# Two fused transformer layers: column-wise modulation weights, keys and values in two halves, sums on VectorE, throwaway products in TensorE's waits

## The chip, the cores and the metric
One core of a Trainium2 chip runs the whole program. The metric is the device time of one execution in microseconds. Everything is float32; a float32 product appears in the profile as two instructions (so "x64" is 32 products).

## What is computed
A first layer on 256 tokens (width 1024), with 256 context tokens that give keys and values only, then a second layer. Cut to what the change touches:

```
sh1, sc1, gt1, sh2, sc2, gt2 = split(silu(c) @ w_mod + b_mod)       # the same for c_ctx
hx = rms_norm(x, norm1_g) * (1 + sc1) + sh1                          # hc: the same for ctx
qx, kx, vx, bx, cx, ux = in_proj(hx, w_in);  _, kc, vc, ... = in_proj(hc, w_in)
x = x + gt1 * merge_out(attention(qx, [kc, kx], [vc, vx]), bx * conv(cx * ux))
hx2 = rms_norm(x, norm2_g) * (1 + sc2) + sh2
x = x + gt2 * moe(hx2)        # 4 groups x 8 experts, 2 of 32 per token; silu(h @ gate) * (h @ up) @ down
x = rms_norm(x, final_g)
# second layer: h = [meta tokens; x]; retention and stick-breaking heads from rmsnorm(h) @ w_in_2, then swiglu
```

w_mod is 1024 x 6144: the first two of its six parts (shift and scale 1, 2048 columns) are needed before anything else, the other four only after the attention.

## The kernel before
Each engine has one instruction stream in the order of the code; semaphores connect them. The first layer's weights come as chunks of 2 MB through a ring of slots 0, 1, 2, 3 and 5 (keys and values, 1 MB, have a buffer of their own, w_kv). The list `order` (L290) is SP's queue: (kind, number, slot). SP waits for the slot's previous user and issues, strictly in this order, so that a wait holds up all loads behind it. Kinds: W_A, four chunks of the first two parts of w_mod, each two of the eight rows that a partition holds, all 2048 columns; W_B, eight chunks of the other four parts, one row (4096 columns) each; W_KV, W_Q, W_GB, W_GC, W_U, column blocks of w_in.

TensorE: `modulate_A(k)` (L1820) and `modulate_B(k)` (L1827) multiply a chunk by the 32 columns of condT (silu of c and c_ctx), in four column groups of the array, and add one to `mod_psum` each (A: 1 to 4, B: 5 to 12). After the fourth A chunk ScalarE copies the sums (modA), TensorE turns them (bank 2), VectorE makes `mods` from them (L1033 to L1040), and then applies them to the context tokens (L1043), ScalarE to the x tokens (L693). `project` (L1862) then makes keys and values of the four blocks of 128 tokens. Then come B chunks 0 and 1, Q of blocks 2 and 3, B chunk 2, `conv_blocks` for gb, the turning of queries and keys, gc, the scores of two head pairs, B 3 and 4, u, B 5, 6 and 7, and the attention. VectorE in the meantime normalises and rotates queries and keys block by block (L1048 to L1076, the power on POOL), copies their turned form (L1082, L1083: `qkT_ready`), and goes on with the softmax.

Routing: after the logits (L2021) VectorE finds group and experts, TensorE counts places (L2025, L2026: `rank_psum`), then three `residual` calls (L2012: identity products that put x into the banks of the sum) follow, and the loop over experts. One `expert` (L2030) on TensorE: gather by a 0/1 product (L2035), the scatter matrix (L2040), gate and up (L2056), down (L2064), scatter-add (L2071). Two experts use slots 0 to 2 and 3 to 5 (3 MB each, gate, up, down); SP refills a slot when its products are through (L493). The first pair stands outside the loop (the fourth `residual` is in its first expert), 15 pairs are in it. The weights of the second layer go to three slots of 2 MB, from when the expert before the last is through.

End of the first layer: two squares and a power give the row scale, VectorE scales the rows (hn, L1354), TensorE turns them (four banks: 2 t + h for token block t and half h of the width), VectorE copies each bank with the gain (L1347) and reports once, `hnT_ready`; then TensorE starts with `unit(0)` (L2099).

## Time and profile before

| | us |
|---|---|
| median of three runs | 1574.33 (1571.95 to 1577.77) |
| the profiled execution | 1573.36 |
| its span, first to last instruction | 1571.5 |
| TensorE busy (products) | 1296.0 |
| VectorE busy | 514.4 |
| ScalarE busy | 194.8 |
| POOL busy | 41.3 |
| bytes from memory | 445.41 MB, 284 GB/s over the span |
| mean granted TensorE clock | 0.927 of 2.4 GHz |

The page divides the span into 40 slices of 39.3 us. Its groups are instructions of one line, with the mean of one and what ended the engine's idle time before them. Lines such as L1808 (transposes) and L1816 (modulation) are helpers used at several places: the timeline tells which use it is. "PE" is TensorE, "PEld" its weight loads, "DVE" VectorE, "ACT" ScalarE.

### The profile page before, as it was taken

Reading aid. Unit: us, or ns where it says so; the run is one execution under the profiler, and the core shown is the slowest. Engines: PE = TensorE matmul, PEld = TensorE weight load, DVE = VectorE, ACT = ScalarE, POOL = GpSimd, SP = SyncE. Lnnn points to the kernel's source line nnn. Section 1 sums busy time; section 2 is a strip of 40 time slices with the busy share of each in tenths; the row PEclk is TensorE's granted clock in tenths of the full one; section 3 lists DMA queues with packets and bytes.
Section 4 is the critical chain, followed back from the end, with each engine's and each line's share of the span. In section 5 each row is a group of like instructions: output and inputs, shape, how many; then the busy total and the mean of one; then the engine's idle time right before and its main releaser. Section 6 shows DMA issues by size and latency. Waiting matters only on the chain.

```text
span 1571.5 us, 25432 instructions
## 1 busy us (share of the span) xinstructions
PE 1296.0 (82%) x11158; PEld 837.0 (53%) x11158; DVE 514.4 (33%) x975; ACT 194.8 (12%) x400; POOL 41.3 (3%) x84
## 2 busy tenths in 40 slices
PE   4999887666666666666666799999999999999998
PEld 3786454433344334343333666558644467688843
DVE  1236332111111111111111312542446464456653
ACT  4214100000000000000000122220011210111100
POOL 1111000000000000000000100000000000000000
PEclk9999999888888888888788899999999999999999
DMA  9957889999999999999999733333344335345541
GB/s 369 368 219 264 324 372 428 430 430 430 430 430 430 430 431 431 433 432 431 432 430 423 281 107 108 108 138 131 107 161 161 107 125 196 118 151 175 176 183 54
DMA packets 82490, 447.32 MB, mean 285 GB/s; under 512 B 3916, under 2 KB 27632, under 8 KB 67968
## 3 DMA queue, kind: packets, MB, share of 16 engines
q1 hardware_dynamic: 80160, 441.20, 70.0%
q10 hardware_dynamic: 1008, 3.74, 0.6%
q0 software_dynamic: 1264, 1.55, 0.4%
q8 instruction: 43, 0.70, 0.2%
q14 instruction: 15, 0.12, 0.0%
HBM read 445.41 MB, written 1.06 MB: 284 GB/s over the span
## 4 chain that ended last, share of the span: by engine, by line
issue 85%; PE 9%; DMA 2%; DVE 1%; POOL 1%; DVEq 0%; POOLq 0%; SPq 0%; ACT 0%
PE PS L1883 3%; PE PS L1869 2%; DMA mem<-in_w_mod 2%; PE PS L1954 2%; PE PS L1816 1%; PE PS L1808 0%; PE PS L2015 0%; PE PS L2056 0%; DVEq L1090 0%; DVE mem L1099 0%; DVE mem L1130 0%; POOL mem L625 0%; DVE mem L1089 0%; POOL mem L572 0%; PE PS L1943 0%
## 5 line engine op out<-in xcount | busy, mean ns | idle before, releaser
L2056 PE MATMUL PS<-mem 128*32 128x192 f32 x4096 | 209.6, 365 | 108.5 <-DMA mem<-in_w_up 75.7
L2056 PEld LDWEIGHTS PS<-mem 128*32 128x32 f32 x4096 | 150.5, 122 | 161.1 <-DMA mem<-in_w_up 86.2
L2064 PE MATMUL PS<-mem 128*32 128x256 f32 x1536 | 140.7, 540 | 101.1 <-DMA mem<-in_w_down 95.2
L2064 PEld LDWEIGHTS PS<-mem 128*32 128x32 f32 x1536 | 62.9, 151 | 172.5 <-DMA mem<-in_w_down 106.4
L2117 PE MATMUL PS<-mem 128*128 128x256 f32 (+1 forms) x392 | 124.1, 472 | 1.1 <-issue 1.1
L2483 PE MATMUL PS<-mem 128*128 128x256 f32 x560 | 122.6, 379 | 0.0
L2099 PE MATMUL PS<-mem 128*128 128x256 f32 (+1 forms) x512 | 115.6, 387 | 0.8 <-DVE mem L1347 0.8
L2483 PEld LDWEIGHTS PS<-mem 128*128 128x128 f32 x560 | 105.6, 190 | 14.2 <-ACT mem L968 0.3
L1273 DVE TENSOR_TENSOR mem<-mem,PS 128x192 f32<-128x192 f32 x32 | 11.3, 354 | 302.8 <-ACT mem L773 302.8
L2099 PEld LDWEIGHTS PS<-mem 128*128 128x128 f32 x512 | 96.8, 190 | 18.1 <-DVE mem L1347 1.2
L2326 PE MATMUL PS<-mem 128*128 128x512 f32 x224 | 98.4, 594 | 0.7 <-ACT mem L889 0.7
L2117 PEld LDWEIGHTS PS<-mem 128*128 128x128 f32 x392 | 73.4, 190 | 42.4 <-issue 35.9
L1277 DVE TENSOR_TENSOR mem<-PS,mem 128x256 f32<-128x256 f32 x32 | 13.6, 424 | 199.9 <-PE PS L2064 199.9
L2326 PEld LDWEIGHTS PS<-mem 128*128 128x128 f32 x224 | 41.9, 190 | 53.3 <-issue 51.8
L2532 PE MATMUL PS<-mem 128*128 128x512 f32 x154 | 66.4, 592 | 0.0
L1808 PE MATMUL PS<-mem 128*128 128x128 f32 x248 | 37.7, 294 | 22.5 <-DVE mem L1022 11.9
L771 ACT ACTIVATE mem<-PS 128x256 f32<-128x256 f32 x32 | 12.3, 383 | 334.1 <-PE PS L2040 334.1
L1808 PEld LDWEIGHTS PS<-mem 128*128 128x128 f32 x248 | 31.3, 152 | 38.5 <-issue 20.3
L2071 PE MATMUL PS<-mem 32*128 32x256 f32 x512 | 36.7, 400 | 17.6 <-DVE mem L1277 17.6
L773 ACT ACTIVATE mem<-PS 128x192 f32<-128x192 f32 x32 | 10.6, 330 | 307.7 <-PE PS L2056 307.7
L2532 PEld LDWEIGHTS PS<-mem 128*128 128x128 f32 x154 | 29.2, 190 | 35.9 <-issue 35.9
L2071 PEld LDWEIGHTS PS<-mem 32*128 32x128 f32 x512 | 23.1, 184 | 37.4 <-DVE mem L1277 36.7
(343 smaller groups left out, 1335.9 us busy)
## 6 DMA issues: line engine op xcount, KB each, us to landing
mem<-in_w_gate SPq DMA_DIRECT2D x32, 3072.0 KB, 38.7
mem<-in_w_up SPq DMA_DIRECT2D x32, 3072.0 KB, 39.2
mem<-in_w_down SPq DMA_DIRECT2D x32, 3072.0 KB, 38.7
mem<-in_w_in SPq DMA_DIRECT2D x26, 2048.0 KB, 7.8
mem<-in_w_mod SPq DMA_DIRECT2D x12, 2048.0 KB, 16.7
mem<-in_w_ffn_in SPq DMA_DIRECT2D x22, 1024.0 KB, 6.6
mem<-in_w_ffn_out SPq DMA_DIRECT2D x5, 2048.0 KB, 7.9
mem<-in_w_ret_out SPq DMA_DIRECT2D x4, 2048.0 KB, 7.9
```

The costliest lines, as they stand in the source:

```text
L1808: last = pe.transpose(PS[:, bank, rows * i:rows * i + rows], s, ident[0:rows, 0:rows])
L1869: last = mm(PS[:, bank, 0:width], hT[:, c, P * t:P * t + P], w[:, c, :], start=c == 0, stop=c == KD - 1)
L1883: last = mm(PS[:, 6 + m % 2, 0:TOK], w[:, c, P * (m % 4):P * (m % 4) + P], hT[:, c, TOK:2 * TOK], start=c == 0, stop=c == KD - 1)
L1954: last = mm(PS[:, 2 + n, :], mixT[:, first + c, P * t:P * t + P], weights[:, c, CW * o:CW * o + CW], start=start and c == 0, stop=stop and ...
L2056: last = mm(PS[32 * gg:32 * gg + 32, 2 * h + 1, 192 * j:192 * j + 192], xTe[:, h, c, :], w[:, o:o + 192], start=c == 0 and j == 0, stop=c ...
L2064: last = mm(PS[32 * gg:32 * gg + 32, 2 * h, 0:256], hTe[:, h, j, :], slots[:, 3 * h + 2, o:o + 256], start=j == 0, stop=j == JE - 1, skip_ ...
L2071: last = mm(PS[:, 4 + gg, 256 * t:256 * t + 256], back[own, h, P * t:P * t + P], yexp[own, h, :], start=False, stop=True, skip_group_check ...
L2099: last = mm(PS[:, bank, off:off + n], w[:, c, col:col + P], rhs(c), start=c == 0, stop=c == KD - 1, skip_group_check=True)
L2117: last = mm(PS[:, bank, 0:width], x[:, c, :], w[:, c, :], start=product in ("m1", "m2", "m7") and c == 0, stop=product in ("m2", "m4", "m3 ...
L2326: last = mm(PS[:, bank, :], x[:, c, :], w[:, c, :], start=start and c == 0, stop=stop and c == 3, skip_group_check=True)
L2483: last = mm(PS[:, fi_bank(bank, j), 0:256], x[:, c, :], part[:, c, :], start=start and c == 0, stop=stop and c == 3, skip_group_check=True)
L2532: return mm(PS[:, bank, :], x, w, start=j == 0, stop=j == FB // 2 - 1, skip_group_check=True)
```

## The change
1. The four W_A chunks are blocks of 512 columns with all eight rows, in the order shift low, scale low, shift high, scale high. The first two give the modulation of the lower four of eight width blocks. W_KV is queued after the second. `turned_A(half)` turns and `mods` are made by halves; `keys_values(half)` makes keys and values from the lower four width blocks, then chunks 2 and 3 are multiplied, then the upper four follow. Keys and values use banks 4 to 7.
2. B chunks 0 to 3: VectorE scales chunk 0 by its column of condT and adds 1, 2 and 3 in turn, in place (`accumulated`, steps 0 and 1 ahead of token block 2, steps 2 and 3 behind block 3 and ahead of the copies of queries and keys). TensorE multiplies only the sum, by ones, where chunk 3's product was. The slots of chunks 0 to 2 come free by `modB_acc`.
3. The four `residual` calls move into waits of the routing; `keep_busy` issues products of the identity whose result is not used: 2 and 6 around the rank products, 3 in the first expert, 4 and 4 in the last, 16 before the rows are turned.
4. The last pair is outside the loop, on SP and TensorE. The down weights of the last expert come as two transfers, and their products wait for each half.
5. VectorE copies the turned banks in the order 0, 2, 1, 3 and reports after the second and the fourth; `unit(0)` waits for each half.

```diff
...
-        order = [(W_A, 0, 0), (W_A, 1, 1), (W_A, 2, 2), (W_A, 3, 3), (W_KV, 0, 4), (W_Q, 0, 5), (W_B, 0, 0), (W_B, 1, 1),
+        ACC = 3
+        order = [(W_A, 0, 0), (W_A, 1, 1), (W_KV, 0, 4), (W_A, 2, 2), (W_A, 3, 3), (W_Q, 0, 5), (W_B, 0, 0), (W_B, 1, 1),
                  (W_GB, 0, 2), (W_B, 2, 3), (W_GC, 0, 0), (W_U, 0, 1), (W_B, 3, 5), (W_B, 4, 3), (W_B, 5, 2), (W_B, 6, 0), (W_B, 7, 5)]
...
-        freed_mod = {W_A: 1, W_B: 5}
+        freed_mod = {W_A: 1, W_B: 5 - ACC}
...
+                    if prior[0] == W_B and prior[1] < ACC:
+                        name, value = "modB_acc", prior[1] + 2
                     sp.wait_ge(S[name], value)
                 if kind == W_A:
-                    sp.dma_start(chunk(kind, i), w_mod[:, 2 * i:2 * i + 2, 0:2 * D]).then_inc(w_full[s], 16)
+                    first = D * (i % 2) + CW * (i // 2)
+                    sp.dma_start(chunk(kind, i), w_mod[:, :, first:first + CW]).then_inc(w_full[s], 16)
...
+            def load_halves(s, e):
+
+                dst = slots[:, s, :].rearrange("p (o j d) -> p o j d", o=1, d=D)
+                half = JE // 2
+                sp.dma_start(dst[:, :, 0:half], w_down[:, e:e + 1, 0:half]).then_inc(w_full[s], 16)
+                sp.dma_start(dst[:, :, half:JE], w_down[:, e:e + 1, half:JE]).then_inc(S["w_half"], 16)
...
-            with sp.Fori(1, PAIRS - 1) as it:
+            with sp.Fori(1, PAIRS - 2) as it:
                 load_pair(it + 1, it)
+            load_pair(PAIRS - 1, PAIRS - 2, last=True)
...
-            a.wait_ge(S["mod_psum"], 4)
-            a.activation(modA, PS[:, 1, :], ACT.Copy).then_inc(S["modA_evac"], 1)
-            a.wait_ge(S["mods_ready"], 1)
-            for c in range(KD):
-                a.activation(hT[:, c, TOK:2 * TOK], hT[:, c, TOK:2 * TOK], ACT.Identity, bias=mods[:, 0, 8 + c:9 + c],
-                             scale=mods[:, 0, c:c + 1]).then_inc(S["hTx_ready"], 1)
+            for half in range(2):
+                a.wait_ge(S["mod_psum"], 2 * half + 2)
+                a.activation(modA[:, 256 * half:256 * half + 256], PS[:, 1 - half, 0:256], ACT.Copy).then_inc(S["modA_evac"], 1)
+                a.wait_ge(S["mods_ready"], half + 1)
+                for c in range(4 * half, 4 * half + 4):
+                    a.activation(hT[:, c, TOK:2 * TOK], hT[:, c, TOK:2 * TOK], ACT.Identity, bias=mods[:, 0, 8 + c:9 + c],
+                                 scale=mods[:, 0, c:c + 1]).then_inc(S["hTx_ready"], 1)
...
+            for half in range(2):
+                own = slice(4 * half, 4 * half + 4)
+                shifts = slice(8 + 4 * half, 12 + 4 * half)
+                v.wait_ge(S["modT_psum"], half + 1)
+                columns_of = PS[:, 2 + half, 0:256].rearrange("p (u g w) -> p u g w", u=2, g=4)
+                for r in range(2):
+                    v.tensor_tensor(mods[:, r, own], columns_of[:, 1, :, r], b_scale[:, own], ALU.add)
+                    v.tensor_tensor(mods[:, r, shifts], columns_of[:, 0, :, r], V["b_mod"][:, own], ALU.add)
+                v.drain()
+                for r in range(2):
+                    v.tensor_tensor(mods[:, r, own], mods[:, r, own], V["norm1_g"][:, own], ALU.mult)
+                v.drain().then_inc(S["mods_ready"], 1)
+                if half == 0:
+                    v.wait_ge(S["xnT_evac"], 8)
+                for c in range(4 * half, 4 * half + 4):
+                    v.tensor_scalar(hT[:, c, 0:TOK], hT[:, c, 0:TOK], mods[:, 1, c:c + 1], mods[:, 1, 8 + c:9 + c],
+                                    ALU.mult, ALU.add).then_inc(S["hTc_ready"], 1)
...
+            def accumulated(k):
+
+                chunk_landed(v, W_B, k)
+                if k == 0:
+                    v.tensor_scalar(chunk(W_B, 0), chunk(W_B, 0), condT[:, 0, 0:1], None, ALU.mult)
+                else:
+                    v.drain()
+                    v.scalar_tensor_tensor(chunk(W_B, k), chunk(W_B, k), condT[:, k, 0:1], chunk(W_B, k - 1), ALU.mult, ALU.add)\
+                        .then_inc(S["modB_acc"], 2 if k == 1 else 1)
 
             v.wait_ge(S["ld_vec"], 16 * (len(VEC) + 3))
             for t in range(4):
+                if t == 2:
+                    for k in range(ACC - 1):
+                        accumulated(k)
...
                 last.then_inc(S["qk_ready"], 1)
 
+            accumulated(ACC - 1)
+            accumulated(ACC)
 
             v.wait_ge(S["qkT_psum"], 3)
...
-            for n in range(4):
+            for n in (0, 2, 1, 3):
                 t, h = n // 2, n % 2
...
+                if t == 1:
+                    last.then_inc(S["hnT_ready"], 1)
...
             def modulate_A(k):
 
+                half, u, w = k // 2, k % 2, chunk(W_A, k)
                 chunk_landed(pe, W_A, k)
-                for half in range(2):
-                    last = modulate(2 * k + half, chunk(W_A, k)[:, half], 4, 1)
+                for c in range(KD):
+                    for gg in range(4):
+                        last = mm(PS[32 * gg:32 * gg + 32, 1 - half, P * u:P * u + P], condT[:, c, :], w[:, c, P * gg:P * gg + P],
+                                  start=c == 0, stop=c == KD - 1, skip_group_check=True)
                 last.then_inc(S["mod_psum"], 1)
 
+            def turned_A(half):
+
+                pe.wait_ge(S["modA_evac"], half + 1)
+                transposes(2 + half, [modA[:, P * n:P * n + P] for n in (2 * half, 2 * half + 1)]).then_inc(S["modT_psum"], 1)
             def modulate_B(k):
 
-                chunk_landed(pe, W_B, k)
-                modulate(k, chunk(W_B, k), 8, 4).then_inc(S["mod_psum"], 1)
+                if k == ACC:
+                    pe.wait_ge(S["modB_acc"], ACC + 1)
+                    by = K["ones"][:, 0:32]
+                else:
+                    chunk_landed(pe, W_B, k)
+                    by = condT[:, k, :]
+                modulate(k, chunk(W_B, k), 8, 4, by, k == ACC).then_inc(S["mod_psum"], 1)
...
+            def keys_values(half):
+
+                w = chunk(W_KV)
+                for t in range(4):
+                    for c in range(4 * half, 4 * half + 4):
+                        if t in (0, 2):
+                            pe.wait_ge(S["hTc_ready" if t == 0 else "hTx_ready"], c + 1)
+                        last = mm(PS[:, 4 + t, 0:256], hT[:, c, P * t:P * t + P], w[:, c, :], start=c == 0, stop=c == KD - 1,
+                                  skip_group_check=True)
+                    if half:
+                        last.then_inc(S["qkv_psum"], 1)
...
             chunk_landed(pe, W_KV)
-            for t in range(4):
-                project(t, W_KV, t)
-            modulate_B(0)
-            modulate_B(1)
+            pe.wait_ge(S["xnT_evac"], 8)
+            keys_values(0)
+            modulate_A(2)
+            modulate_A(3)
+            turned_A(1)
+            keys_values(1)
             chunk_landed(pe, W_Q)
-            pe.wait_ge(S["qkv_evac"], 4)
             for t in range(2, 4):
                 project(t, W_Q, t)
-            modulate_B(2)
+            pe.wait_ge(S["qkv_evac"], 4)
             conv_blocks(W_GB, 0)
...
+            def keep_busy(bank, n):
+
+                for _ in range(n):
+                    mm(PS[:, bank, 0:P], ident, ident, start=True, stop=True, skip_group_check=True)
...
+            for gg in range(3):
+                residual(gg)
+            pe.wait_ge(S["gexp_in"], 1)
+            residual(3)
+            pe.wait_ge(S["eexp_in"], 1)
+            keep_busy(1, 2)
+
             pe.wait_ge(S["onehot_ready"], 1)
             pe_chosen = chosen.rearrange("p t e -> p (t e)")
             mm(PS[:, 2, 0:2 * E], K["before"], pe_chosen, start=True, stop=True)
             mm(PS[:, 3, 0:2 * E], K["ones"], pe_chosen, start=True, stop=True).then_inc(S["rank_psum"], 1)
-            for gg in range(3):
-                residual(gg)
-
-            def expert(n, h, p, first=False):
+            keep_busy(1, 6)
...
                 if first:
-                    residual(3)
+                    keep_busy(3, 3)
...
+                if last_one:
+                    keep_busy(0, 4)
                 for j in range(JE):
+                    if last_one and j == JE // 2:
+                        keep_busy(0, 4)
+                        pe.wait_ge(S["w_half"], 16)
...
-            with pe.Fori(1, PAIRS) as it:
+            with pe.Fori(1, PAIRS - 1) as it:
                 for h in range(2):
                     expert(it, h, it * 4 + (2 * h + 1))
+            for h in range(2):
+                expert(PAIRS - 1, h, (PAIRS - 1) * 4 + (2 * h + 1), last_one=h == 1)
...
+            keep_busy(0, 16)
             for n in range(4):
                 t, h = n // 2, n % 2
                 pe.wait_ge(S["hn_ready"], 1 + t)
...
+                    if halves and c == KD // 2:
+                        pe.wait_ge(S["hnT_ready"], 2)
...
```

## Rows read from the trace of the kernel before

**Rows 1.** The page, TensorE's busy tenths and the transfer rate in 40 equal slices.
```profile
PE   4999887666666666666666799999999999999998
...
GB/s 369 368 219 264 324 372 428 430 430 430 430 430 430 430 431 431 433 432 431 432 430 423 281 107 108 108 138 131 107 161 161 107 125 196 118 151 175 176 183 54
```

**Rows 2.** Busy us of each engine by stretch, then granted clock, DMA share, GB/s.
```profile
205.00:210.00 5.00, 4.89 (x105) 4.34 (x107) 2.55 (x11) 0.38 (x1) 0.00 (x0) 1.00 0.27 77
...
197.00:203.00 6.00, 5.36 (x15) 4.53 (x16) 3.86 (x20) 0.81 (x1) 0.00 (x0) 0.52 0.97 412
```

**Rows 3.** SP issues from 4.2, 13.5, 27.8; landings of those and of 88.1.
```profile
4.17 1.44 SPq L482 DMA_DIRECT2D mem<-in_w_in  x1
...
13.48 14.31 SPq L482 DMA_DIRECT2D mem<-in_w_in  x1
...
27.83 4.78 SPq L477 DMA_DIRECT2D mem<-in_w_mod  x1
...
mem<-in_w_in SPq DMA_DIRECT2D x1, 1024.0 KB, 31.5
...
mem<-in_w_in SPq DMA_DIRECT2D x1, 2048.0 KB, 27.6
...
mem<-in_w_mod SPq DMA_DIRECT2D x1, 2048.0 KB, 18.2
...
mem<-in_w_mod SPq DMA_DIRECT2D x1, 2048.0 KB, 7.2
```

**Rows 4.** Timeline from 32 to 109 us: start, us, engine, line, operation, count.
```profile
32.81 3.23 PE L1816 MATMUL PS<-mem 128*32 128x128 f32 x64 [1.14 <-DMA mem<-in_w_mod]
...
38.84 15.74 PE L1869 MATMUL PS<-mem 128*128 128x256 f32 x64 [1.42 <-DVE mem L1043]
...
54.51 3.70 PE L1816 MATMUL PS<-mem 128*32 128x128 f32 x128
...
66.76 0.82 DVE L1052 TENSOR_REDUCE mem<-mem 128x10 f32<-128x640 f32 x1 [16.38 <-ACT mem L703]
...
74.86 0.82 DVE L1052 TENSOR_REDUCE mem<-mem 128x10 f32<-128x640 f32 x1
...
87.88 1.47 PE L1808 MATMUL PS<-mem 128*128 128x128 f32 x12
...
89.39 1.29 DVE L1082 COPY mem<-PS 128x512 f32<-128x512 f32 x2 [6.54 <-PE PS L1808]
...
103.09 1.99 PE L1892 MATMUL PS<-mem 64*128 64x512 f32 x8
...
108.64 14.08 PE L1883 MATMUL PS<-mem 128*128 128x256 f32 x64
```

**Rows 5.** VectorE's groups by form: busy us, mean ns of one.
```profile
L1631 DVE SCALAR_TENSOR_TENSOR mem<-mem 128x1024 f32<-128x1024 f32 x3 | 3.8, 1282 | 0.4 <-POOL mem L635 0.4
...
L1631 DVE SCALAR_TENSOR_TENSOR mem<-mem 128x512 f32<-128x512 f32 x2 | 1.4, 749 | 0.9 <-POOL mem L635 0.9
...
L1022 DVE TENSOR_SCALAR mem<-mem 128x1024 f32<-128x1024 f32 x4 | 3.0, 753 | 11.6 <-ACT mem L669 11.6
```

**Rows 6.** Timeline of the routing.
```profile
197.64 0.69 PE L2025 MATMUL PS<-mem 128*128 128x64 f32 x2 [4.79 <-DVE mem L1219]
...
198.55 4.88 PE L2015 MATMUL PS<-mem 128*128 128x256 f32 x12
...
200.07 0.51 DVE L1245 TENSOR_SCALAR mem<-mem 128x32 f32<-128x32 f32 x2
...
206.05 5.41 PE L2056 MATMUL PS<-mem 128*32 128x192 f32 x128
```

**Rows 7.** Timeline of one early expert and of the last expert's end.
```profile
212.94 2.80 PE L2064 MATMUL PS<-mem 128*32 128x256 f32 x48 [1.49 <-DVE mem L1275]
...
864.83 4.48 PE L2064 MATMUL PS<-mem 128*32 128x256 f32 x48 [2.82 <-DMA mem<-in_w_down]
...
877.62 3.68 PE L1808 MATMUL PS<-mem 128*128 128x128 f32 x16 [6.61 <-DVE mem L1354]
```

59 lines of the change are left out of this document (22 added, 37 removed).

## Prediction
> **What bounds the kernel now.** I read the page first, then stretches by engine, then the order of time. The page's slices [rows 1] show three regimes. From the seventh of the 40 slices (236 us) to the 22nd (864 us) the transfers run at 423 to 433 GB/s while TensorE idles some third of the time: the 32 experts' weights set the pace. Behind that, to the end, TensorE is always busy. Ahead of it (40 to 190 us) the rate falls to 219 GB/s and TensorE is nearly always busy. So the end moves only by (a) when the steady expert stream starts, (b) what follows its last byte, (c) TensorE time behind it. Stream and second part are not themselves changed. At 205 to 210 us the transfers move 77 GB/s [rows 2]: the stream waits until the first expert frees its gate slot, with some 4.5 us of idle in front of the refill. An earlier first expert therefore starts the stream earlier, one to one.
>
> **Part 1, modulation by columns, keys and values in halves.** A column chunk comes in 2 KB pieces instead of 8 KB. The two megabytes for Q, also in 2 KB pieces, landed at 13.5 + 27.6 = 41.1 us, 5.4 behind keys/values (4.2 + 31.5 = 35.7); the following 16 KB-row chunk landed at 27.8 + 18.2 = 46.0, 4.9 later [rows 3]. I take +0.45 us per column chunk. The fourth chunk now also lies behind the 1 MB of keys/values (35.7 less 32.8 = 2.9 us): it lands at 32.8 + 1.8 + 2.9 = 37.5 [rows 3, 4]. The first half of keys and values (6.9 us) fits ahead of that. Then: product 2.0 to 3.2 (I take 2.4), copy, transposes and mods 2.3 (before, 2.8 between 36.04 and 38.84 for twice as much), second half 32 instructions at 0.22 = 6.9: keys/values end at 49.1 against 54.6 before [rows 4], 5.4 us gained. Bounds: 4.4 if the clock is low in the first half, 6.3 if the transfers leave no gap (between the second and third chunk before there was one of about 0.9).
>
> The Trainium skill, "DMA: Bandwidth & Descriptors", Specifications, puts line rate at pieces of 512 B and more. By it the column chunks would cost nothing extra and all that follows would lie 1.8 us earlier; the trace disagrees, 5.4 against 4.9 us for the same bytes, and the sum goes by the trace.
>
> **Part 2, three products fewer on TensorE.** Chunks 0, 1 and 2 of the second part each cost 1.85 us (two in 3.70 [rows 4]): 5.5 us. With TensorE alone counted, U's products, at 108.64 before, would start at 49.1 + 14.0 (Q) + 14.0 (gb) + 1.3 + 14.0 (gc) + 2.0 (scores) + 3.7 (two chunks) = 98.1: 10.6 us gained.
>
> **What takes its place.** VectorE multiplies and sums 128x4096. A scalar_tensor_tensor of 1024 took 1.282 us, of 512 0.749 [rows 5], 1.04 ns per element beyond: 4.48 us for 4096 (upper bound, in proportion to 1024: 5.1; lower, in proportion to the 0.753 of a tensor_scalar of 1024, 3.0). The plain multiplication: 3.0 us at most. Sums 0 and 1 stand ahead of the third token block's normalisation. Chunk 1 lands at 51.0 + 1.8 = 52.8, so sum 1 ends at 57.5; Q of block 2 ends at 56.1 and VectorE could begin with it at 57.7 (before, at 66.76 after an end at 65.2): hidden, at the limit. A block takes 8.1 us (66.76 to 74.86 [rows 4]), so both are ready at 57.8 + 16.2 = 74.0, ahead of the 77.1 at which TensorE wants them. Then sum 2 (78.6). Only now SP may issue U's load, as its slot holds chunk 1; behind U's wait in SP's queue stand chunks 3 to 7. A chunk issued to idle transfers landed after 7.2 us [rows 3]; U in 2 KB pieces: 86.3, chunk 3: 91.3. Sum 3 stands in VectorE's order ahead of the copies of queries and keys (2.0 us [rows 4]) and waits for chunk 3: 91.3 + 4.6 + 2.0 = 97.9. TensorE is through with gc at 92.4, so the scores wait 5.5 us, an idle time that before was not there. Chunk 4's slot is free only after sum 3 (95.9): it lands at 103.2, so its product starts at 103.9 at the earliest, and U's at 105.6.
>
> What this idle time does to the clock: before, TensorE idle from 192.9 to 197.6 was followed by 12 instructions of 128x256 at 0.41 us each instead of 0.22, and the granted clock was 0.52 of 2.4 GHz over 197 to 203 us [rows 2, 6]. So scores and chunk 3 (3.9 us) run partly at 1.2 GHz; about half of what this costs (1 to 2 us) lies beside the wait for chunk 4. The Trainium skill, "TensorE: Matmul & The Clock Gate", HAM oscillation, says that idle gaps between bursts throttle the next burst; by that rule every product of this stretch until U starts late (up to 2 us more), and the throwaway products elsewhere are its remedy. By the trace I keep U at 105.6: **3.0 us gained of 10.6.** Bounds: 0 (sums at 5.1, low clock until U) and 10.6. I stay near the low end, as each link of the VectorE chain has a row. Everything from U to the logits is untouched and moves along, POOL's row transfers and the first expert loads too.
>
> **Part 3, routing.** Before, 12 identity products (4.88 us at the low clock) stood between rank and first gather; the picks were ready at 200.07 + 0.51 = 200.58, but the identity products ended at 203.4 [rows 6]. Now those 12 (2.6 us) and the last 4 run in the waits for the softmax chain; two throwaway products end before the one-hot at 197.6. Six after the rank cost 12 instructions at 0.12 (1.47 for such 12 [rows 4]) or, at half the clock, twice that: 1.4 to 2.8: with the rank through at 198.3 they end at 199.7 or 201.3 (0.2 of overlap). Gather at 200.3 to 201.3, and three throwaways (0.7) replace 1.03 us before the gate products. The VectorE and ScalarE steps behind it (2.7 us from gather to gate) stay. Gate products begin at 203.3 to 204.0 instead of 206.05: 2.7 us gained (bounds 2.0 and 2.8). It can be no more than the 4.5 us of idle transfers.
>
> **Part 4, end of the stream.** The last load lands at 864.8, then 48 instructions in 4.48 us, most of them at the low clock, as 48 took 2.80 at full [rows 7]. Now 24 of them run before the second half is there (from 863.4: a chain of 1.5 us, as in the idle ahead of the 2.80, follows the up products' end at 862.0); two rounds of 8 throwaway instructions (0.9 each, 1.7 at the low clock) fill waits, but the second stands in front of the last half when that has landed already. End at 863.4 + 1.4 + 0.9 + 1.4 = 867.2 instead of 869.3 at full clock; 870.6 at the low clock. So between +1.3 and -2.1; I take 1.6 gained, as TensorE is now busy from 857.5 almost without a break. Peeling the last pair costs nothing: TensorE waits for the queued weights there (2.8 us for the last ones [rows 7]), and a slot freed later finds other loads still queued.
>
> **Part 5, turning the normed rows.** Sixteen throwaway products (32 instructions: 3.8 us at full, some 7 at half clock) lie in the 6.6 us that TensorE waits for VectorE [rows 7]. The 16 transposes then ran in 3.68 us [rows 7], 0.23 each where 12 at full clock took 0.12 each [rows 4]: 0.9 per bank, and VectorE copies each in turn. The new order lets the first products start after the third bank's copy instead of the fourth: 0.9 to 1.0 us gained at the low clock. At the full one a bank takes 0.5 and VectorE's copies (0.69 for 512 elements, as the copies in [rows 4] of two in 1.29) set the pace: some 0.7 more. I take 1.4. Cover gone: if the 16 run cold and late, up to 0.4 lost. The second part then is TensorE-bound and moves along.
>
> **Sum.** 3.0 + 2.7 + 1.6 + 1.4 = 8.7 us. The profiled execution took 1573.36 (span 1571.5), so 1564.7. The median of the three runs is 0.97 above it: 1565.6, taken as 1565.5.
>
> **Rivals.** (A) *The front gains nothing*: sum 3 and the clock push U back to 108.6. For it: four links in series with 12.7 us of transfers among them, each able only to be late. Against it: 3 us of margin. Time 1565.5 + 3 = 1568.5. Chance 0.25. (B) *The sums hide*: if they cost 3.0 us each, or U and chunk 3 come sooner, U starts up to 7.6 earlier: 1558. Against it: rows 5. Chance 0.12. (C) *Slower: the column pieces of w_mod*. They lie 24 KB apart, and no row shows that pattern; w_in's pieces lie 9 KB apart. Each extra microsecond on a chunk moves the fourth chunk, and with it keys/values, Q, both token blocks, the sums and U, by four. At 2.2 us per chunk the whole 8.7 is gone; at 5 us (twice the time) the result is 1565.5 + 20 = 1585. For it: nothing but the missing row. Chance 0.07. (D) *The throwaways cost at the end*: low clock in the last expert and in the transposes, 2.9 + 0.4 + 0.4 less gained: 1569. Chance 0.08. (The change doing nothing at all is excluded: the moved identity products alone were on the path.)
>
> **How the numbers follow.** Forecast 0.48 with its own range 1562 to 1568.5, A 0.25, B 0.12, C 0.07, D 0.08. About 0.5% (7.9 us, below 1566.5) is what a measurement of this kernel can tell from no change. Two thirds of the forecast case, all of B and a small share of A (if other terms go well) lie below it: 0.48. Slower by as much: C and a little for mishaps, 0.09. The rest 0.43. The range takes in A, D and B: 1558 to 1572.
>
> **What would show it.** Landing of the fourth column chunk at 37 to 38 us (C: beyond 46). TensorE idle 4 to 7 us ahead of the scores, released by VectorE's copies (B: under 1), and U's products from 105.6. Four VectorE instructions of 4096 with 2.4 to 3.0 us for the first and 4.5 for the others. The gather 3.1 us or less after the rank products. The last 48 down products in two groups; the first second-part product 1 to 2 us earlier relative to the normed rows. Wrong would be any change of rate in the stream or of TensorE's pace behind it.

## The result and the profile after

| | before | after |
|---|---|---|
| median, first comparison (16 runs each) | 1573.72 (1570.49 to 1577.77) | 1569.46 (1567.25 to 1572.83) |
| median, later comparison (23 and 12 runs) | 1573.75 | 1569.83 (1567.69 to 1573.01) |
| profiled execution, its span | 1573.36, 1571.5 | 1567.25, 1565.4 |
| mean granted TensorE clock | 0.927 | 0.932 |

The ratio is 0.9976 [0.9967, 0.9984], in the later comparison 0.9979 [0.9969, 0.9989]: about 4 us less, where 8.7 were forecast. The profiled execution, 6.1 us below that of before, was the fastest of its 16.

TensorE in the front of the changed kernel, as the timeline has it (start, us, engine, line, operation, count of instructions, two for each product, idle time before and what ended it); it answers to [rows 4]:
```profile
26.74 7.14 PE L1923 MATMUL PS<-mem 128*128 128x256 f32 x32 [1.40 <-DVE mem L1063]
33.82 1.95 PE L1862 MATMUL PS<-mem 128*32 128x128 f32 x64
36.59 1.95 PE L1862 MATMUL PS<-mem 128*32 128x128 f32 x64 [0.82 <-DMA mem<-in_w_mod]
...
40.79 7.17 PE L1923 MATMUL PS<-mem 128*128 128x256 f32 x32 [1.31 <-DVE mem L1063]
...
96.59 3.79 PE L1948 MATMUL PS<-mem 64*128 64x512 f32 x8 [5.95 <-DVE mem L1118]
100.30 4.19 PE L1852 MATMUL PS<-mem 128*32 128x128 f32 x128
104.42 14.08 PE L1939 MATMUL PS<-mem 128*128 128x256 f32 x64
```
L1923 is a half of keys and values, L1862 a column chunk, L1948 the scores, L1852 chunks 3 and 4, L1939 at 104.42 the products of U. VectorE in the same stretch, the multiplication, two of the three sums and the last copy:
```profile
48.15 2.35 DVE L1071 TENSOR_SCALAR mem<-mem 128x4096 f32<-128x4096 f32 x1
52.30 4.49 DVE L1074 SCALAR_TENSOR_TENSOR mem<-mem 128x4096 f32<-128x4096 f32 x1 [1.81 <-DMA mem<-in_w_mod]
...
90.25 4.48 DVE L1074 SCALAR_TENSOR_TENSOR mem<-mem 128x4096 f32<-128x4096 f32 x1 [12.82 <-DMA mem<-in_w_mod]
...
95.85 0.68 DVE L1118 COPY mem<-PS 128x512 f32<-128x512 f32 x1
```
The fourth column chunk's products begin at 36.59, each sum takes 4.48, and the scores wait 5.95 us for VectorE, which itself waited 12.82 for chunk 3. Between the starts of the first two chunks' products lie 5.3 us (17.09 to 22.43); before they were 4.9 (17.10 to 21.96). So a chunk in 2 KB pieces costs some 0.5 more.

The routing, which answers to [rows 6], with the stretch at the refill of the stream, which answers to the first of [rows 2] (busy us by engine, granted clock, DMA share, GB/s):
```profile
192.87 0.43 PE L2094 MATMUL PS<-mem 128*128 128x64 f32 x2 [0.60 <-DVE mem L1254]
...
193.37 1.56 PE L2078 MATMUL PS<-mem 128*128 128x128 f32 x12
195.41 1.07 PE L2103 MATMUL PS<-mem 128*32 128x256 f32 x16 [0.48 <-DVE mem L1280]
...
198.29 5.41 PE L2124 MATMUL PS<-mem 128*32 128x192 f32 x128
```
```profile
205.00:210.00 5.00, 4.27 (x72) 2.47 (x76) 1.48 (x6) 0.00 (x0) 0.00 (x0) 1.00 0.99 417
```
From rank to gate products it is now 5.42 us; before it was 8.41 (197.64 to 206.05, [rows 6]): 3.0 gained. The transfers at 205 to 210 move 417 GB/s instead of 77.

The last expert and the way into the second part, which answers to [rows 7]:
```profile
849.62 4.09 PE L2124 MATMUL PS<-mem 128*32 128x192 f32 x64 [2.92 <-DMA mem<-in_w_up]
853.64 1.16 PE L2078 MATMUL PS<-mem 128*128 128x128 f32 x8
855.16 1.50 PE L2137 MATMUL PS<-mem 128*32 128x256 f32 x24 [0.35 <-DVE mem L1310]
856.59 1.16 PE L2078 MATMUL PS<-mem 128*128 128x128 f32 x8
858.23 1.50 PE L2137 MATMUL PS<-mem 128*32 128x256 f32 x24 [0.48 <-DMA mem<-in_w_down]
860.27 1.15 PE L2144 MATMUL PS<-mem 32*128 32x256 f32 x16 [0.55 <-DVE mem L1312]
867.52 6.33 PE L2078 MATMUL PS<-mem 128*128 128x128 f32 x32 [6.10 <-issue]
873.69 1.91 PE L1844 MATMUL PS<-mem 128*128 128x128 f32 x16
875.94 9.33 PE L2177 MATMUL PS<-mem 128*128 128x256 f32 x42 [0.35 <-DVE mem L1382]
```
Both halves of the down products run at full clock. But the sixteen throwaways (L2078, x32) start 6.1 us after the combine (L2144), for "issue": nothing that the profile shows held them. They end where the normed rows have long been there (VectorE is through with them at 868.0 and 869.3), and the transposes (L1844) begin at 873.69. Before, the first product of the second part (the line behind the transposes) came 11.07 us after the end of the combine (871.01 to 882.08); here it is 14.52 (861.42 to 875.94). In the six further profiles with the sixteen in this place it is 13.7 to 15.6.

By stretch, in the two profiled executions (the four bounds are read from the timelines):

| stretch | before | after | gained |
|---|---|---|---|
| start to logits | 191.99 | 187.22 | 4.8 |
| logits to end of the combine | 679.0 | 674.2 | 4.8 |
| end of the combine to the second part's first product | 11.1 | 14.5 | -3.5 |
| from there to the end of the span | 689.4 | 689.5 | 0 |

The profiled time less the start of the logits is 1380.0 us here, and 1379.9 and 1380.0 in two further profiles of the same kernel (e6, e15 below); in two profiles of the kernel before it is 1381.4 and 1381.2. So behind the logits the change gains 1.3 us, and the profiles of the changed kernel differ only ahead of them.

### The profile page after: what moved, and what is told of

Read it like the earlier page. It is cut to its first block, busy times and chain, and to the rows that moved or that the text cites. A ratio compares the mean times of both kernels' runs of the same rounds, so it can differ in the third digit from the quotient of the medians.

```text
span 1565.4 us, 25179 instructions
## 1 busy us (share of the span) xinstructions
PE 1293.6 (83%) x11036; PEld 837.3 (53%) x11036; DVE 530.3 (34%) x985; ACT 195.1 (12%) x401; POOL 41.4 (3%) x84
## 4 chain that ended last, share of the span: by engine, by line
issue 89%; PE 5%; DVE 2%; POOL 1%; DMA 1%; POOLq 1%; DVEq 1%; ACT 0%; SPq 0%
PE PS L2011 2%; PE PS L1939 1%; DMA mem<-in_w_mod 1%; DVE mem L1074 1%; POOL mem L587 0%; PE PS L1852 0%; PE PS L2124 0%; DVE mem L1134 0%; DVEq L1125 0%; POOL mem L579 0%; DVE mem L1165 0%; PE PS L1948 0%; PE PS L1844 0%; POOL mem L640 0%; POOLq L586 0%
## 5 line engine op out<-in xcount | busy, mean ns | idle before, releaser
L2124 PE MATMUL PS<-mem 128*32 128x192 f32 x4096 | 205.3, 360 | 103.8 <-DMA mem<-in_w_up 71.5
L2561 PEld LDWEIGHTS PS<-mem 128*128 128x128 f32 x560 | 105.6, 190 | 14.2 <-ACT mem L984 0.3
L2144 PE MATMUL PS<-mem 32*128 32x256 f32 x512 | 36.7, 400 | 17.6 <-DVE mem L1312 17.6
L1844 PE MATMUL PS<-mem 128*128 128x128 f32 x248 | 36.4, 286 | 16.2 <-DVE mem L1038 12.0
L789 ACT ACTIVATE mem<-PS 128x192 f32<-128x192 f32 x32 | 10.6, 330 | 298.4 <-PE PS L2124 298.4
L1844 PEld LDWEIGHTS PS<-mem 128*128 128x128 f32 x248 | 29.9, 146 | 31.8 <-issue 20.4
L2144 PEld LDWEIGHTS PS<-mem 32*128 32x128 f32 x512 | 23.1, 184 | 37.8 <-DVE mem L1312 37.1
```

Of the source, the lines that this page charges most:

```text
L1844: last = pe.transpose(PS[:, bank, rows * i:rows * i + rows], s, ident[0:rows, 0:rows])
L2124: last = mm(PS[32 * gg:32 * gg + 32, 2 * h + 1, 192 * j:192 * j + 192], xTe[:, h, c, :], w[:, o:o + 192], start=c == 0 and j == 0, stop=c ...
L2144: last = mm(PS[:, 4 + gg, 256 * t:256 * t + 256], back[own, h, P * t:P * t + P], yexp[own, h, :], start=False, stop=True, skip_group_check ...
L2561: last = mm(PS[:, fi_bank(bank, j), 0:256], x[:, c, :], part[:, c, :], start=start and c == 0, stop=stop and c == 3, skip_group_check=True)
```

## The experiments

**Job 1: the sixteen throwaways, and those of the last expert.** `e1_no16` leaves the sixteen out:
```diff
-            keep_busy(0, 16)
             for n in range(4):
```
`e2_16_ahead` has them behind the combine, but ahead of the value load and the `If` over the extra sweeps, whose body does not run here:
```diff
+            keep_busy(0, 16)
             pe.wait_ge(S["route_ready"], 1)
             extra = pe.value_load(extra_i[0:1, 0:1], min_val=0, max_val=SWEEPS - 1)
             with pe.If(extra > 0):
...
-            keep_busy(0, 16)
```
`e3_markers` puts single throwaways ahead of the value load, between load and `If`, and behind the `If`, in place of the sixteen. `e4_no_throwaways` leaves out every throwaway: in the routing, in the last expert and the sixteen.

> The changed kernel without the 16 throwaway products ahead of the turning of the normed rows; all else as changed. Theory 1 (the throwaways stand behind TensorE's load of a value and its jump over the code of the extra sweeps, start 6.1 us after the last combine products, run 6.3 us at the low clock and hold the transposes back by 5.7 us): the first transpose starts 6.6 us after the combine products end, as before the change, the first product of the second part 10 to 10.2 us after it (14.5 with them, 11.1 before), and the time falls by 4 to 4.5 us, to about 1565. Rival 2 (the delay is one of the clock or of the peeled last pair, and comes without them too): the transposes start 12 us after the combine products, no change of time.

> The 16 throwaway products stand ahead of the wait, the value load and the jump instead of behind them. Theory 1a (the sequencer goes on to load and jump while the products still run): they run in 3.5 us right behind the combine products, the transposes start at 6.6 us behind these as in e1, at full clock or partly so; time as e1 or up to 0.7 us below. Theory 1b (load and jump begin only when the products are through): the transposes start at about 9.5 us, time 3 us above e1. Rival 2: no change against the changed kernel.

> In place of the 16 throwaway products one stands ahead of the value load, one between the load and the jump, one behind the jump: a clock for each step. Theory 1: the first is through within 0.3 us of the combine products, the second comes 1 to 3 us later (the load), the third at 6.1 us (the jump and the fetch of code). Rival: the second comes at 6 us and the third right behind it, then the load is all of it. Time as e1 within 1 us.

> No throwaway product anywhere (routing, last expert, ahead of the transposes); the identity products stay where the change put them, the down weights of the last expert in two halves. If the throwaways in the routing and in the last expert keep the clock up: the last 48 down products take up to 2 us longer in sum and the gather stays within 0.5 us; time 0 to 2 us above e1. If they only fill: as e1 or up to 1 us below, as the second eight instructions stood in front of the last half.

The end of the combine and what follows it, in e1_no16, e2_16_ahead, e3_markers:
```profile
865.51 1.15 PE L2144 MATMUL PS<-mem 32*128 32x256 f32 x16 [0.55 <-DVE mem L1312]
873.27 3.68 PE L1844 MATMUL PS<-mem 128*128 128x128 f32 x16 [6.61 <-DVE mem L1389]
876.88 3.46 PE L2176 MATMUL PS<-mem 128*128 128x256 f32 x12
```
```profile
862.52 1.15 PE L2144 MATMUL PS<-mem 32*128 32x256 f32 x16 [0.55 <-DVE mem L1312]
863.60 3.84 PE L2078 MATMUL PS<-mem 128*128 128x128 f32 x32
872.54 3.68 PE L1844 MATMUL PS<-mem 128*128 128x128 f32 x16 [5.11 <-issue]
```
```profile
865.53 0.71 PE L2078 MATMUL PS<-mem 128*128 128x128 f32 x4
871.79 0.80 PE L2078 MATMUL PS<-mem 128*128 128x128 f32 x2 [5.55 <-issue]
```
In e3 the markers ahead of and behind the value load run back to back (x4 in 0.71 us); the one behind the `If` comes 5.55 us later. So it is the `If` that holds TensorE: the comparison with the loaded value and the jump over the body. The marker between them does not need the loaded value, so a late arrival of it isn't excluded by e3. VectorE has the same load and a jump over a body of its own (L1346, L1347), behind an instruction that ends at 861.14 in the changed kernel, and goes on at 862.16:
```profile
862.16 2.35 DVE L1365 TENSOR_TENSOR mem<-PS,mem 128x1024 f32<-128x1024 f32 x2 [1.01 <-PE PS L2144]
```
So there both take at most 1.0 us. A sign of what TensorE waits for is in the DMA views: inside each such idle time one packet of 16 KB moves in an instruction queue (q8), and TensorE goes on 2.4 to 2.8 us after it (packet at 864.8 in the changed kernel, 869.2 in e3, 869.8 in e2, 872.2 in e14). In e2 the packet comes later with the throwaways. In e14 (below) TensorE stops a second time within the sixteen, and this stop has a packet of its own, at 878.6:
```profile
881.26 1.16 PE L2033 MATMUL PS<-mem 128*128 128x128 f32 x8 [1.62 <-issue]
```
That points to code being fetched; it is a coincidence in time, and no run takes the fetch away.

Before, the stop lay inside the 6.61 us that TensorE waits for VectorE anyway. In e2 the sixteen are through early, but the stop starts only behind them (5.11 of issue), and the transposes run in 3.68 us as without them. From the end of the combine to the second part's first product: e1 10.2, e3 10.3, e4 10.2, e2 12.5, after 14.5. The reordering alone is worth the 0.9 between 11.07 and 10.2.

The medians: e1 1567.31 (ratio 0.9954 [0.9938, 0.9970]), e2 1566.83 (0.9962 [0.9949, 0.9975]), e4 1568.50 (0.997 [0.9958, 0.9981]), e3 1568.73 once; before 1574.05. e1's gain against the changed kernel is 2.2 by the medians and 3.5 by the ratios, where 4 to 4.5 were expected; the 4.3 are there in the stretch, but e1's profile had U at 109.86 us, which led to the next question. For e2 theory 1b holds in the trace (12.5 against 10.2 us), but not its "time 3 us above e1": the medians are level, and nothing here shows why. The profiled times less the logits are 1376.2 (e1) and 1379.1 (e2), 2.9 apart. e4's median does not rank it against e1: its spread is 1564.03 to 1572.10. In its trace, from the landing of the last up weights to the end of the combine takes 10.6 us, against 11.8 in the changed kernel and 13.5 before, and both halves of the down products ran in 1.50 at full clock without any throwaway. One pair of profiles does not settle this stretch, though: over all runs with halves it is 10.5 to 12.5 in the ten profiles with throwaways in the last expert and 10.6, 11.0, 10.6 and 12.7 in the four without (e4, e8, e10, e13). No gain by them shows.

**Job 2: does the front vary, and is VectorE's chain its limit?** `e5_before_again` and `e6_after_again` are the two kernels unchanged. `e7_u_first` turns two orders round:
```diff
             accumulated(ACC - 1)
-            accumulated(ACC)
             ...
             v.tensor_copy(kT, PS[:, 2, :]).then_inc(S["qkT_ready"], 1)
+            accumulated(ACC)
...
+            conv_blocks(W_U, 2 * CV)
             modulate_B(3)
             modulate_B(4)
-            conv_blocks(W_U, 2 * CV)
```
`e8_best` is e4 with that edit.

> The kernel before, unchanged, profiled a second time. Question: does its front vary from one execution to the next as that of the changed kernel seems to (U's first product at 104.42, 106.50, 106.61, 109.03 and 109.86 us in five profiles with equal code there)? Theory 2a (the granted clock of TensorE runs free, and each low stretch that falls on dense work costs what it covers): U starts at 108.6 plus or minus 2, and the difference is found in products of keys/values or Q that took 0.4 us for two instead of 0.22 each. Theory 2b (only the new front, with its waits for pieces of keys/values, draws low stretches): U within 0.3 us of 108.64.

> The changed kernel, unchanged, profiled a second time. The sum of steps of its first profile (first product of U 4.2 us earlier than before, routing 3.0, last expert 1.7, the way from the combine to the second part 3.4 lost) gives 1567.3, while its median was 1569.5. Theory: the first profile had a lucky front; a second one has U at 106 to 110 us, one half of keys and values at 8.5 us or more instead of 7.1, and a time of 1568 to 1571. The way from the end of the combine to the second part's first product is 13.5 to 15 us again, whatever the front does. Rival: U at 104.4 again, time about 1567.

> The changed kernel with the copies of queries and keys ahead of the fourth sum on VectorE, and U's products ahead of those of chunks 3 and 4 on TensorE; the order of the loads is unchanged. My theory (what holds the front is the VectorE chain of sums with the wait for chunk 3 in it and the late chunk 4, not TensorE): the scores follow gc without a wait (at 90 to 95 us instead of 96.6), U starts at 93 to 98, the products of chunks 3 to 6 end 4 to 7 us sooner than in the changed kernel, and the time falls to 1563 to 1566. Rival (the seventh chunk of the second part or the transfers behind it, landing at 118.3, sets the rest of the front anyway): U early, but the logits move by less than 2 us and the time is 1567.5 to 1569.5.

> The same front as in the run with U first, the identity products of the residual moved as in the change, and no throwaway product anywhere. If the terms add up: front as there (4 to 6 us sooner than in the changed kernel), routing 2 to 3 us as before, the way from the combine to the second part 10.2 to 10.6 us instead of 14.5. Theory (they add): 1560 to 1563. Rival (one of them is hidden behind another; for instance without throwaways the low clock takes back what the removed queueing gives): 1564 to 1567.

e5 had U at 108.69 and logits at 192.11 (1573.28 us in all), within 0.12 of the first profile. e6 had U at 109.68 and logits at 192.48 (1572.42). Its front, first the two halves with what lies between:
```profile
29.04 10.02 PE L1923 MATMUL PS<-mem 128*128 128x256 f32 x32 [1.40 <-DVE mem L1063]
38.98 3.70 PE L1862 MATMUL PS<-mem 128*32 128x128 f32 x128
...
101.92 3.79 PE L1948 MATMUL PS<-mem 64*128 64x512 f32 x8 [5.46 <-DVE mem L1118]
105.64 4.11 PE L1852 MATMUL PS<-mem 128*32 128x128 f32 x128
109.68 14.08 PE L1939 MATMUL PS<-mem 128*128 128x256 f32 x64
```
The same 32 instructions took 10.02 us, not 7.14, and began 2.3 later; the stall of 5.5 us ahead of the scores stayed, as Q, gb and gc and then VectorE's chain all moved along. In e1, whose front is equal, the window from 26 to 34 us was granted 0.64 of full clock:
```profile
26.00:34.00 8.00, 5.98 (x22) 4.76 (x23) 2.84 (x12) 2.14 (x5) 0.00 (x0) 0.64 1.05 387
```
So the front of before repeats itself and the new one does not, which is theory 2b's first part. (Before has slow stretches too, but the same ones each time: its keys and values took 15.74 in all three profiles, e14's included.) That the waits ahead of the halves are the cause does not follow; see job 4.

e7: 1564.33 (0.9942 [0.9922, 0.9962]); e8: 1562.68 (0.9925 [0.9905, 0.9944]), inside its theory's 1560 to 1563. In e7 both halves ran low (9.98 and 8.86 us), and still the scores began at 95.77 and U at 97.68, 12 us before e6's; the sum of chunk 3 now lies beside U's products:
```profile
95.77 1.99 PE L1948 MATMUL PS<-mem 64*128 64x512 f32 x8
97.68 7.17 PE L1939 MATMUL PS<-mem 128*128 128x256 f32 x32
105.31 7.17 PE L1939 MATMUL PS<-mem 128*128 128x256 f32 x32 [0.45 <-DVE mem L1146]
```
The logits moved by half of that (186.61 against 192.48). Of the 12.0, 4.0 are the products of chunks 3 and 4 (105.64 to 109.68 in e6), which now follow U and still have to be made; of the other 8, some 2 go into the waits for later chunks (idle times of 0.3 and 1.5 us for the transfers at 118 and 123 us). The median is 5.1 us below the changed kernel's, by the ratios 5.3. The scores came a little later than the 90 to 95 expected; U and the time are where the theory had them. From logits to gate products e8 took 11.74 and e7, with the throwaways of the routing, 11.08: these buy 0.7 us, by a gather at full clock (1.07 against 1.94). In e4, also without throwaways, the gather ran at full clock, and it was 11.28. But in both the gate and up products behind it took 6.32 and 6.37 us instead of 5.41, so to the end of these the throwaways are worth 1.1 to 1.6.

**Job 3: the clock in the front, the routing, the halves.** `e9_warm_front` adds throwaways to the changed kernel:
```diff
             pe.wait_ge(S["ld_consts"], 16)
+            keep_busy(2, 10)
             xn_T(0)
...
+            keep_busy(2, 3)
             modulate_A(0)
...
+            keep_busy(2, 3)
             modulate_A(1)
...
+            keep_busy(1, 3)
             keys_values(0)
...
+            keep_busy(1, 3)
             keys_values(1)
```
`e10_best2` has e7's order, these throwaways and those of the routing, and none in the last expert or behind the combine. `e11_routing_old` puts `residual(0)` to `residual(2)` back behind the rank products and `residual(3)` behind the picks. `e12_no_halves` loads the last down weights whole, without throwaways from there on.

> The changed kernel with throwaway products of TensorE added in the waits of its front only: ten ahead of the first transposes, three ahead of each of the first two column chunks and three ahead of each half of keys and values; all else unchanged, the sixteen ahead of the turning of the normed rows too. Theory 2b (the halves of keys and values run at the low clock in most executions, because the waits just ahead of them let it fall): now both halves take 7.1 to 7.2 us, U's first product comes at 104.4 to 105.5, and the time falls by 3 to 4.5 us against the changed kernel's 1569.5, to 1565 to 1566.5. Rival 2c (the low stretches come whatever TensorE does in the short waits; the throwaways only delay): one half still at 8.5 us or more, U at 106.5 to 110.5, time 1568.5 to 1571.

> The changed kernel with U first (as in the earlier run), the throwaways of the routing kept, those of the last expert and the sixteen ahead of the transposes left out. Against the run with no throwaway anywhere (1562.68): theory (those of the routing buy 0.5 to 1 us between logits and gate products, as 11.1 us against 11.7 in the two profiles): 1561.5 to 1562.5. Rival (they are noise): 1562.3 to 1563.5. Against the run with U first and all throwaways (1564.33) both expect 1.5 to 3.5 us less, as the 3.5 us between combine and second part are saved.

> The changed kernel with only the routing as before: twelve identity products of the residual behind the rank products and the last four behind the pick transposes of the first expert, no throwaways there. Theory (the moved products were worth 3.0 us, the stream starts later by that much): from the logits to the issue of the second gate load 16 us instead of 13.0, time 1571.5 to 1573. Rival (some of it is hidden by the loads in flight): 13 to 14.5 us, time 1569.5 to 1571.

> The changed kernel with the last down weights loaded whole as before, and without the throwaways of the last expert and the sixteen ahead of the transposes. From the landing of the last up weights to the end of the combine it was 13.5 us before, 11.8 in the changed kernel and 10.6 in the run without throwaways. If the loading in halves makes the gain: 12 us where the 48 down products run at full clock (2.80 us), up to 13.5 where they run at the low one (4.48). If halves buy nothing: 10.6 to 11.0.

e9's halves both ran at full clock, the second behind its throwaways:
```profile
27.19 7.17 PE L1931 MATMUL PS<-mem 128*128 128x256 f32 x32 [0.16 <-DVE mem L1063]
...
39.64 0.83 PE L1894 MATMUL PS<-mem 128*128 128x128 f32 x6
41.11 7.17 PE L1931 MATMUL PS<-mem 128*128 128x256 f32 x32 [0.64 <-DVE mem L1063]
```
Its six times lie between 1567.59 and 1569.09 (median 1568.53). So the halves are theory 2b's and the time is rival 2c's (1568.5 to 1571): the gain over the changed kernel is 0.9 us by the medians and 2.7 by the ratios (0.9959 [0.9947, 0.9971]), whose intervals overlap. U came at 105.83 and the logits at 188.68, 1.5 later than in the first profile of the changed kernel, as chunk 4 landed only at 103.9. But the upper times of the changed kernel are gone (below, job 4). The expectation had taken e6's front for the typical one.

e10: 1558.16 (0.9898 [0.9883, 0.9913], four runs, 1557.40 to 1560.24), U at 92.88 us, logits at 181.97. Because it also had the front's throwaways, its median does not answer what its expectation asked of those in the routing.

e11: 1571.50 (0.9985 [0.9975, 0.9995]). From logits to gate products it was 13.43 us against 11.07, so the moved products were worth 2.4 here and, against before's 14.06, 3.0; the difference is a low stretch that began 1.1 us earlier. By medians it is 2.0 (1571.50 against 1569.46), by the two ratios 1.4. The time is at the lower edge of the theory's, and its 16 us from the logits to the issue of the second gate load came as 16.3 (208.46 less 192.17).

e12: 1567.34 once. The last down products and the combine:
```profile
850.33 2.81 PE L2121 MATMUL PS<-mem 128*32 128x192 f32 x64 [3.13 <-DMA mem<-in_w_up]
858.28 4.96 PE L2129 MATMUL PS<-mem 128*32 128x256 f32 x48 [5.14 <-DMA mem<-in_w_down]
863.79 1.15 PE L2136 MATMUL PS<-mem 32*128 32x256 f32 x16 [0.54 <-DVE mem L1309]
```
From the landing of the up weights (850.3) to the end of the combine 14.6 us, above all three figures of the expectation; 10.6 with halves (e4). The 48 instructions in one block took 4.96 us, mostly at half clock, behind 5.14 us of idle. Halves shorten that idle and leave half of the products behind it: at full clock the 48 would take 2.2 less, so about 1.9 of the 4.0 are the order and 2.2 the clock. Of the 1.9, 0.6 is a later landing of the down weights behind the up weights (7.95 us against 7.38 in e4).

**Job 4, because the front was still open.** `e13_best2_cold` is e10 without the front's throwaways; `e14_old_front` has parts 3 to 5 on the front of before; `e15_after_third` is the changed kernel.

> The kernel of e10_best2 without the throwaways of the front. (e10_best2 had them as well: ten ahead of the first transposes, three ahead of each of the first two column chunks and of each half of keys and values; its expectation did not say so.) U first, routing throwaways kept, none in the last expert and none ahead of the transposes. Theory 2b (the low clock in keys and values is what the front's throwaways remove, and with U first nothing covers it): one or both halves of keys and values above 8.5 us, U at 95 to 98 instead of 92.9, time 3 to 5 us above e10's 1558.2: 1561 to 1563. Rival 2c (the clock of e10's profile was luck): its times spread from 1558 to 1563 and the median is within 1.5 us of e10's.

> Parts 3 to 5 of the change on the front of the kernel before: modulation weights in rows, keys and values in one piece, all eight second-part chunks through TensorE; routing, last expert in halves, sixteen throwaways and the order of the transposes as in the changed kernel. U at 108.6 and logits at 192.0 as before. From the logits to the combine 674.1 as in the changed kernel (679.1 before), from there to the second part 14.5 (11.07 before): 1.5 us below the kernel before. If the front is worth what the profiles of equal code average to (logits at 190.05 against 192.05, 2.0 us), the time is 1.5 below before and 2 to 2.8 above the changed kernel. Rival (the front is worth the predicted 3.0 or the 4.8 of the first profile, and the rest correspondingly less): level with the kernel before or above it.

> The changed kernel once more, in the same job as the two others. Median 1568.5 to 1570.5, spread of 4 us or more between its runs (theory 2b: the front falls into two or three patterns of low clock).

| | median | ratio to before |
|---|---|---|
| e15_after_third | 1569.83 | 0.9979 [0.9969, 0.9989] |
| e14_old_front | 1572.21 | 0.9986 [0.9978, 0.9995] |
| e13_best2_cold | 1561.63 | 0.9925 [0.9912, 0.9939] |
| before | 1573.75 | |

The sum splits: parts 3 to 5 are worth 1.5 us (1573.75 less 1572.21) and the new front 2.4 more. e14's own profile, the slowest of its twelve, had 15.6 us from the combine to the second part, with the second stop in it. From logits to combine it had 677.4 and not the expected 674.1: the last up weights landed 664.9 us after the logits instead of 662.4, for no reason that the views show, and the products on them took 5.28 us instead of 4.09. Its gate products kept the 11.07.

The times of e13 fall into two groups (1559.26 to 1560.49, and 1562.76 to 1563.63, three each) and so do those of e15 (1567.69 to 1569.86, seven; 1571.80 to 1573.01, five). e9 and e10, with the front's throwaways, show only the lower one. In the first comparison's 16 times there is no such gap, and the kernel before spreads by 6.8 us in this job (1570.92 to 1577.69) with a front that hardly varies in its three profiles; so groups of times alone show little. Nine profiles of the changed front show three patterns:

| profile | halves of keys and values, us | logits |
|---|---|---|
| after, e12, e15 | 7.1 and 7.2 | 187.2, 187.5, 187.7 |
| e2, e4 | 8.5, 8.8 and 7.2 | 189.4, 189.3 |
| e3, e6, e11, e1 | 9.9 to 10.1 and 8.9 | 191.8, 192.5, 192.2, 192.7 |

Their mean is 190.0 against 192.0 in the two profiles of before (191.5 in e14, with the same front).

What sets the patterns apart shows ahead of the halves. The waits just before them are the same in all nine, and in e7, e8 and e13: 1.4 and 1.3 us. So theory 2b's cause, these waits, fails: 7.14 us and 10.02 us both follow a wait of 1.40. The 64 instructions of the first column chunk do differ. They took 1.95 or 1.96 us in the four profiles with quick halves (the changed kernel's first, e12, e15, e13) and 2.97 to 3.64 in the eight others. In the changed kernel's first profile and in e6:
```profile
17.09 1.96 PE L1862 MATMUL PS<-mem 128*32 128x128 f32 x64 [1.43 <-DMA mem<-in_w_mod]
```
```profile
17.93 3.52 PE L1862 MATMUL PS<-mem 128*32 128x128 f32 x64 [2.18 <-DMA mem<-in_w_mod]
```
Where they were slow, the first half began at 28.4 to 29.1 instead of 26.6 to 27.4 and was slow itself. What makes that chunk slow in one execution and not in another stays open: the idle time ahead of it was 1.2 to 2.0 us in the quick profiles and 1.6 to 3.9 in the slow ones.

e13's own profile missed its expectation. It had both halves at full clock (7.14 and 7.17), U at 92.44 and the logits at 181.55, no later than e10's 181.97, all without throwaways in the front. It was 2.1 us slower than e10's (1559.50 against 1557.40), and that lies in the last expert: 12.7 us from the landing of the up weights to the end of the combine, against 10.6. So the 3.5 us between the medians of e10 and e13, inside theory 2b's forecast, are not traced to the front by this pair. That the throwaways, and not chance, keep e9's and e10's times together rests on ten runs, and the intervals of e10 and e13 just touch; which of the five places of throwaways matters was not tried, and the ones ahead of the first chunk are among them.

## Why the forecast missed

Forecast 1565.5, measured 1569.5; the range holds it, but the gain is under half of the 8.7.

**Part 5 failed, in its sign.** The step was "sixteen throwaway products lie in the 6.6 us that TensorE waits for VectorE", with at worst 0.4 lost. It forecast 1.4 gained; 3.5 were lost. I had priced every instruction and not the order of the instruction stream: between the combine and the throwaways stands the `If` over the extra sweeps, 5.1 to 6.2 us that the wait had covered. The throwaways then took 6.3 us, at the low clock, so both together were 5.8 longer than the wait; the transposes behind them, at full clock, gave 1.8 back. The row of before could not show it, as the wait for VectorE ended last [rows 7]. The Trainium skill, "Runtime: NRT & Kernel Launch", Instruction fetch mechanics, says that a taken branch to a page that is not loaded stalls the engine while that page is fetched; the 5.55 us of issue in e3 and the instruction packets inside them agree with that, though no run here shows the fetch itself as the cause. In the traces this step is off by 4.9, more than the 4.4 by which the whole gain fell short; by medians, leaving the sixteen out gives back 2.2, by the ratios 3.5.

**Parts 1 and 2: mechanism right, size near, bound wrong.** The fourth chunk, the 4.48 us sums, the stall (5.5 forecast, 5.95 seen) and its releaser came as forecast, and U's 105.6 lies inside the 104.4 to 109.9. The forecast was 3.0, the comparison with e14 gives 2.4, single profiles from -0.7 (e1 against before at the logits) to 4.8. The lower bound of 0, and the 1 us allowed for a low clock in the first half, were too small: in eight of twelve profiles of this front the first half ran low, in six of them both, and the loss of up to 5 us passes unchanged through Q, gb, gc and VectorE's chain, because that chain hangs on TensorE at both ends. The Trainium skill, "TensorE: Matmul & The Clock Gate", HAM oscillation, speaks of bursts that start slow behind waits, which I had weighed only for the scores. The traces do not tie the halves to it: the same 32 instructions took 7.1 or up to 10.2 us behind equal waits of 1.4. Rival A (0.25) describes the upper group of times (five of e15's twelve), though what moved U there was not the fourth sum but the slow products 70 to 90 us earlier. Rival C is refuted by 36.59 (and by 0.5 us a chunk, near the forecast 0.45), and B did not occur: e7 shows what it would have needed, a turned order.

**Part 3: forecast 2.7**, measured 3.0 in the traces, 1.4 to 2.0 by medians. **Part 4: forecast 1.6**, measured 1.7 (13.5 to 11.8) in the first pair, but not by the throwaways, without which it was 10.6 in e4.

**Rival D** (0.08) named the right place with a near price and for the most part a wrong reason: the low clock, where it was the order of the stream. That its 1569 lies so near 1569.5 is luck. Parts 3 to 5 together: 5.7 forecast, 1.5 measured by e14's median, 1.3 by the profiles behind the logits.

## What to carry to other kernels

A filler instruction is free only if everything ahead of it in its engine's stream, jumps included, is through before the wait it is to fill; place it by the stream, not by the timeline, and take from it no more than the wait less what already hides there. Where an engine's sum is moved to another engine, look at what is queued behind it there: copies first and U first gave 5 us that the moved sums had kept, and the best combination here, e10, is 16 us (0.9898) below the kernel before. Do not take one profile's front for the median: compare a few profiles of equal code before a term is read from a pair.

## What was not expected of the hardware

- An `If` whose body does not run held TensorE for 5.1 to 6.2 us, with one packet of an instruction queue 2.4 to 2.8 us ahead of its end, and products ahead of it delayed its start (e2). The same `If` on VectorE took at most 1.0.
- The front of before repeated within 0.12 us (two profiles, a third 0.5 earlier); the new one came in three patterns, up to 5.5 us apart at the logits, behind equal waits. The profiled times differed by the same 5 us: less the logits they were 1379.9 to 1380.0.
- With five waits of the front filled, the six times of e9 lay within 1.5 us, against 5.3 us in the twelve of e15.
